# A 512-token value projection as seven block products in place of eight

### What is the reference?

```python
x = x + jax.nn.sigmoid(x @ ple_w_gate[i]) * (p[i] @ ple_w_proj[i])
if i == N_A - 1:
    kv = rmsnorm(x, kv_ln_g) @ w_kv_shared            # [512, 1024] @ [1024, 2048]
    k_sh = kv[..., :MIX_WIDTH]                        # sh_k
    v_sh = kv[..., MIX_WIDTH:]                        # sh_v: [512, 1024] @ [1024, 1024]
...
q, gate = jnp.split(rmsnorm(x, ln_g) @ w_in, [MIX_WIDTH], axis=-1)   # sb_gate, sb_q
```

### What was edited?

sh_v is computed as seven products of 256 tokens by 512 features by 512 columns in place of eight. Four operands are sums or differences of blocks of the weight (t1 to t4), and four of blocks of the activations (`s_f`, in 128 x 1024 elements). POOL forms all of them; ACT and DVE split the activation sums and the weight tiles, the latter one feature tile (128 x 512) at a time. The results are gathered in `v_sh` by ACT and DVE with more reads of the PSUM banks. The new work of POOL begins as soon as 12 tiles of x are there; three of its sums stand ahead of `root`. The four input semaphores of x at the start of the kernel become one.

```diff
+class Fast:
+    SPLITS = ("b11", "t1", "t2", "t3", "b21", "b22", "t4")
+    N = 4 * len(SPLITS)
+    def __init__(self, extra, sums):
+        self.extra, self.sums = extra, sums
+        self.home, self.landed = {}, {}
+    def source(self, j):
+        name, k = self.SPLITS[j // 4], j % 4
+        at = {"t1": "t", "t2": "t", "t3": "b12", "t4": "b21"}.get(name, name)
+        return self.home[at, k // 2][:, k % 2, :], name, k // 2
...
+    s_f = put("s_f", [P, 4, 4, T // 2], 64)
+    s_lo = put("s_lo", [P, 4, 4, T // 2], 64, F32R)
+    s_hi = put("s_hi", [P, 4, 4, T // 2], 0, F32R, of=SG)
+    sv_slots = [nc.alloc_sbuf_tensor_at(f"sv_slot{s}", [P, 2, T], F32, offset=SGM - 4096 + 4096 * s) for s in range(3)] \
+        + [put("sv_slot3", [P, 2, T], 80)]
...
-        Linear("sh_v", w_sh, 8, columns(D, 2 * D), True, A0, items("h_kv")),
+        Linear("sh_v", w_sh, 8, columns(D, 2 * D), True, A0, items("h_kv"), fast=Fast(sv_slots, (s_hi, s_lo))),
...
+            if L.fast:
+                L.lpg = Fast.N // 2
+                loads += [(L, g * L.lpg + j, 1, c0, w) for j in range(L.lpg)]
...
+        if L.fast:
+            L.fast.order = []
+            for name in ("b11", "b12", "b22", "b21"):
+                for p in range(2):
+                    r0, c0 = 4 * (name[1] == "2") + 2 * p, L.groups[name[2] == "2"][0]
+                    src = L.w[r0 * P:(r0 + 2) * P, c0:c0 + T].rearrange("(k p) n -> p k n", p=P)
+                    if name == "b12":
+                        to, landed, need = L.fast.extra[p], (S("b12_in"), 32), None
+                    else:
+                        q = n_stage % 4
+                        to, landed, need = stage[q], (loaded[q], 16 * (n_stage // 4 + 1)), stage_free[q]
+                        j = {"b11": 0, "b22": 20, "b21": 24}[name] + 2 * p + 2
+                        stage_free[q] = L.load0 + j
+                        n_stage += 1
+                    L.fast.home[name, p], L.fast.landed[name, p] = to, landed
+                    L.fast.order.append((name, p, to, src, landed, need))
+                L.fast.home["t", 0], L.fast.home["t", 1] = L.fast.extra[2:4]
+            for j in range(Fast.N):
+                ring_need[L.load0 + j] = L.load0 + (j - 3 if j >= 4 else j // 2 - 1)
+            ring_need[L.load0 + Fast.N] = L.load0 + Fast.N - 2
...
+        def load_fast(L):
+            for name, p, to, src, landed, need in L.fast.order:
+                if need:
+                    sp_.wait_ge(S("lo_ready"), need)
+                if name == "b21":
+                    sp_.wait_ge(S("t_ok"), p + 1)
+                sp_.dma_start(to[:, :, :], src).then_inc(landed[0], 16)
...
-        linear("sh_v")
+        def fast(L):
+            G = L.group0
+            here, there = ps[4 * (G % 2):4 * (G % 2) + 4], ps[4 * (1 - G % 2):4 * (1 - G % 2) + 4]
+            banks = {"a": here[0:2], "b": here[2:4], "c": there[0:2], "d": there[2:4]}
+            hi, lo = L.fast.sums
+            def act(k0, t0):
+                return [tuple(t[:, t0:t0 + T // 2] for t in L.acts[k]) for k in range(k0, k0 + 4)]
+            def total(q):
+                return [(hi[:, q, k, :], lo[:, q, k, :]) for k in range(4)]
+            steps = (("a", act(0, 0)), ("c", total(2)), ("b", total(1)), ("d", total(0)), ("a", act(4, 0)), ("c", total(3)), ("d", act(4, T // 2)))
+            pe.wait_ge(S(group_read[G - 2][0]), group_read[G - 2][1])
+            for n, (to, a) in enumerate(steps):
+                if n == 1:
+                    pe.wait_ge(S(group_read[G - 1][0]), group_read[G - 1][1])
+                    pe.wait_ge(S("s_lo"), 2)
+                if n == 2:
+                    pe.wait_ge(S("s_lo"), 4)
+                if n == 4:
+                    pe.wait_ge(S("first_out"), 4)
+                if n == 5:
+                    pe.wait_ge(S("sums_out"), 8)
+                for k in range(4):
+                    r = L.load0 + 4 * n + k
+                    pe.wait_ge(S("lo_ready"), r + 1)
+                    wh, wl = half_slot(w_hi, r), half_slot(w_lo, r)
+                    for m in range(2):
+                        sl = slice(m * P, (m + 1) * P)
+                        mm = three(banks[to][m][:, :], a[k][0][:, sl], a[k][1][:, sl], wh, wl, k == 0 and n < 4, k == 3,
+                                   seeded=n >= 4)
+                    mm.then_inc(S("ring_used"), 1)
+        fast(lin["sh_v"])
+        pe.wait_ge(S("first_out"), 6)
...
+            if L.fast:
+                src, name, p = L.fast.source(k0)
+                if name[0] == "t":
+                    act.wait_ge(S("t_ok"), {"t1": 1, "t3": 3, "t2": 5, "t4": 7}[name] + p)
+                else:
+                    act.wait_ge(*L.fast.landed[name, p])
+                act.wait_ge(S("ring_used"), ring_need[r])
+                act.activation(half_slot(w_hi, r), src, ACT.Copy).then_inc(S("hi_ready"), 1)
...
+            for j in range(Fast.N):
+                split_to(L.load0 + j)
+                if j == 7:
+                    act.wait_ge(S("ring_used"), L.load0 + 4)
+                    act.wait_ge(S("nrm_ok"), 2)
+                    for m in range(2):
+                        evict(t[:, m, T:D], a[m][:, :], m, "first_out")
+                    for m in range(2):
+                        evict(t[:, 2 + m, 0:T], a[m][:, :], 2 + m, "first_out")
+                if j == 23:
+                    act.wait_ge(S("ring_used"), L.load0 + 20)
+                    for m in range(2):
+                        evict(t[:, m, 0:T], a[m][:, :], m, "first_out")
+        linear("sh_k", None, [nothing] * 3 + [hi_two("h_sb", t) for t in range(3)] + [lambda: (hi_two("h_sb", 3)(), sums_hi((2, 0))()), sums_hi((1, 3))])
...
+                if between:
+                    for n in range(4):
+                        reads(count - 1, [n], i)
+                        split_to(end + 2 + min(n, 1), i)
+                    return
...
+        def sums_lo(qs):
+            def do():
+                for n, q in qs:
+                    dve.wait_ge(S("s_hi"), n)
+                    dve.wait_ge(S("s_ok"), (2, 4, 3, 4)[q])
+                    dve.tensor_tensor(s_lo[:, q, :, :], s_f[:, q, :, :], s_hi[:, q, :, :], ALU.subtract).then_inc(S("s_lo"), 1)
+            return do
+        def fast_tokens(L, t):
+            here, there = ps[4 * (L.group0 % 2):4 * (L.group0 % 2) + 4], ps[4 * (1 - L.group0 % 2):4 * (1 - L.group0 % 2) + 4]
+            b, c, d = here[2:4], there[0:2], there[2:4]
+            def add(to, bank, m, other, sem):
+                dve.scalar_tensor_tensor(to, bank[:, :], nrm[:, m:m + 1], other, ALU.mult, ALU.add).then_inc(S(sem), 1)
+            one, two = slice(0, T), slice(T, D)
+            done = "sums_out"
+            for j in range(Fast.N):
+                split_to(L.load0 + j)
+                if j == 15:
+                    dve.wait_ge(S("ring_used"), L.load0 + 12)
+                    dve.wait_ge(S("first_out"), 4)
+                    for m in range(2):
+                        add(t[:, 2 + m, one], b[m], 2 + m, t[:, 2 + m, one], done)
+                if j == 16:
+                    for m in range(2):
+                        add(t[:, m, two], b[m], m, t[:, m, two], done)
+                if j == 19:
+                    dve.wait_ge(S("ring_used"), L.load0 + 16)
+                    dve.wait_ge(S(done), 2)
+                    for m in range(2):
+                        add(t[:, 2 + m, two], d[m], 2 + m, t[:, 2 + m, one], done)
+                if j == 20:
+                    dve.wait_ge(S(done), 6)
+                    for m in range(2):
+                        add(t[:, 2 + m, two], c[m], 2 + m, t[:, 2 + m, two], done)
+                if j == 27:
+                    dve.wait_ge(S("ring_used"), L.load0 + 24)
+                    for m in range(2):
+                        add(t[:, m, two], c[m], m, t[:, m, two], done)
+            split_to(L.load0 + Fast.N)
+            dve.wait_ge(S("ring_used"), L.load0 + Fast.N)
+            for m in range(2):
+                add(t[:, 2 + m, one], d[m], 2 + m, t[:, 2 + m, one], done)
+        linear("sh_k", normed_to(kT_sh, 1), [nothing, nothing, norm(1, 1e-6, "sh_k")] + [lo_two("h_sb", t) for t in range(3)]
+               + [lambda: (lo_two("h_sb", 3)(), sums_lo(((1, 2), (2, 0)))()), sums_lo(((3, 1), (4, 3)))], between=True)
+        fast_tokens(lin["sh_v"], v_sh)
...
+        def times_gain(q, k0, t0, name):
+            by = gains[:, GAIN[name] + k0:GAIN[name] + k0 + 4].rearrange("p (k o) -> p k o", o=1).to_broadcast([P, 4, T // 2])
+            return pool.tensor_tensor(s_f[:, q, :, :], xT[:, k0:k0 + 4, t0:t0 + T // 2], by, ALU.mult)
+        def total(q, a, b, op):
+            return pool.tensor_tensor(s_f[:, q, :, :], s_f[:, a, :, :], s_f[:, b, :, :], op)
+        def weight_sums(L, first):
+            home, landed = L.fast.home, L.fast.landed
+            def chunk_sum(to, a, b, op, n):
+                pool.tensor_tensor(to[:, :, :], a[:, :, :], b[:, :, :], op).then_inc(S("t_ok"), 1)
```

(121 more changed lines are left out.)

### What does the profiler show before the change?

One profiled execution on the slowest core, in us unless ns is written; L12 is line 12 of the kernel. 1 busy time (PEld: TensorE's weight loads), 2 busy tenths in 40 slices (PEclk: granted clock), 3 DMA queues, 4 the chain that ended last, 5 costly groups with the idle time before them and its releaser, 6 DMA issues.

```text
span 1314.1 us, 17855 instructions
## 1 busy us (share of the span) xinstructions
PE 1295.6 (99%) x6478; PEld 1086.5 (83%) x6478; DVE 758.1 (58%) x1209; ACT 642.3 (49%) x1164; POOL 343.7 (26%) x393
## 2 busy tenths in 40 slices
PE   7999999999999999999999999999999999999998
PEld 6998778788888888888888888889888888888986
DVE  5656889735652226898444653335467335578843
ACT  5379888624432325998244433414234234355632
POOL 2238877400000007773000000000000000668620
PEclk9999999999999999999999999999999999999999
DMA  5332100132232232001323333332332421421121
GB/s 192 84 108 65 45 25 15 53 106 97 81 99 97 99 99 73 17 0 32 112 97 93 87 93 97 96 97 64 87 110 82 135 96 49 129 65 49 33 64 65
DMA packets 70867, 104.66 MB, mean 80 GB/s; under 512 B 3476, under 2 KB 31368, under 8 KB 70664
## 3 DMA queue, kind: packets, MB, share of 16 engines
q1 hardware_dynamic: 69584, 99.44, 24.3%
q0 software_dynamic: 1088, 4.17, 1.1%
q10 hardware_dynamic: 120, 0.05, 0.0%
HBM read 101.55 MB, written 2.10 MB: 79 GB/s over the span
## 4 chain that ended last, share of the span: by engine, by line
PE 89%; DVE 5%; issue 3%; ACT 2%; DMA 1%; SPq 0%; DVEq 0%; POOL 0%; ACTq 0%; POOLq 0%
PE ps L496 24%; PE ps L498 23%; PE ps L497 23%; PE ps L700 3%; PE ps L1006 2%; PE ps L858 2%; PE ps L713 1%; PE ps L950 1%; PE ps L679 1%; PE ps L727 1%; PE ps L848 1%; DVE sp L2086 1%; PE ps L849 1%; PE ps L728 1%; DVE sp_l L2091 1%
## 5 line engine op out<-in xcount | busy, mean ns | idle before, releaser
L1689 DVE TENSOR_TENSOR w_lo<-stage,w_hi 128x1024 fp32r<-128x1024 f32 (+4 forms) x188 | 224.1, 1192 | 415.1 <-ACT w_hi L1108 414.9
L1108 ACT ACTIVATE w_hi<-stage 128x1024 fp32r<-128x1024 f32 (+4 forms) x188 | 191.0, 1016 | 457.2 <-PE ps L498 456.8
L496 PE MATMUL ps<-a0h,w_hi 128*128 128x512 f32 x512 | 204.5, 399 | 1.1 <-DVE q_lo L2273 0.8
L498 PE MATMUL ps<-a0h,w_lo 128*128 128x512 f32 x512 | 199.9, 390 | 0.0
L497 PE MATMUL ps<-a0l,w_hi 128*128 128x512 f32 x512 | 199.5, 390 | 0.0
L2375 POOL TENSOR_TENSOR small<-small 128x16 f32<-128x16 f32 (+2 forms) x14 | 32.3, 2311 | 388.0 <-DVE small L1767 284.4
L496 PE MATMUL ps<-w_hi,a0h 128*128 128x512 f32 (+1 forms) x320 | 121.9, 381 | 0.1
L498 PE MATMUL ps<-w_hi,a0l 128*128 128x512 f32 (+1 forms) x320 | 119.9, 375 | 0.0
L497 PE MATMUL ps<-w_lo,a0h 128*128 128x512 f32 (+1 forms) x320 | 119.8, 374 | 0.0
L496 PEld LDWEIGHTS ps<-a0h,w_hi 128*128 128x128 f32 x512 | 96.2, 188 | 20.5 <-DVE w_lo L1689 1.3
L498 PEld LDWEIGHTS ps<-a0h,w_lo 128*128 128x128 f32 x512 | 96.1, 188 | 20.6
(11 more groups left out here) (330 smaller groups left out, 2840.0 us busy)
## 6 DMA issues: line engine op xcount, KB each, us to landing
stage<-in_a_w_in SPq DMA_DIRECT2D x48, 512.0 KB, 3.7
stage<-in_ple_w_gate SPq DMA_DIRECT2D x16, 512.0 KB, 3.3
stage<-in_w_kv_shared SPq DMA_DIRECT2D x16, 512.0 KB, 3.6
stage<-in_sb_w_in SPq DMA_DIRECT2D x16, 512.0 KB, 3.7
stage<-in_a_w_out SPq DMA_DIRECT2D x16, 512.0 KB, 3.4
stage<-in_b_w_in SPq DMA_DIRECT2D x16, 512.0 KB, 3.7
stage<-in_mla_w_in SPq DMA_DIRECT2D x8, 512.0 KB, 3.9
stage<-in_sb_w_out SPq DMA_DIRECT2D x8, 512.0 KB, 3.4
```

What stands on the lines that cost most here:

```text
L496: pe.matmul(bank, wh, mh, start=start and not seeded, stop=False, skip_group_check=seeded)
L498: return pe.matmul(bank, wl, mh, start=False, stop=stop, skip_group_check=seeded)
L1108: act.activation(slab(w_hi[r % 2], L, nk, w), slab(stage[r % 4], L, nk, w), ACT.Copy).then_inc(S("hi_ready"), 1)
L1689: dve.tensor_tensor(slab(w_lo[r % 2], L, nk, w), slab(stage[r % 4], L, nk, w), slab(w_hi[r % 2], L, nk, w), ALU.subtract)\
```

### How long did it take before?

| | us |
|---|---|
| Median of three runs | 1315.89 (1315.56 to 1316.05) |
| Span of the profiled execution | 1314.1 |
| PE busy over the span | 1295.6 (99%) |
| DVE / ACT / POOL busy over the span | 758.1 / 642.3 / 343.7 |
| 346.5 to 388.0: PE / DVE / ACT / POOL busy | 41.44 / 26.34 / 16.12 / 1.04 |
| 388.3 to 430.0: PE / DVE / ACT / POOL busy | 41.70 / 10.38 / 11.22 / 1.04 |

### What was expected?

TensorE was taken to bound the kernel where the change acts: 1315.9 - 5.4 (fewer matmuls) + 6.7 (wait for the late root) + 0.4 (short VectorE waits) = 1317.6 us, range 1315.0 to 1320.0 us.

### What happened to the run time?

The kernel now needs 1.4% more time.

The changed kernel takes 1334.78 us (median; 1334.31 to 1335.08) beside 1315.97 us for the kernel before. The ratio is 1.0142 (95% interval 1.0128 to 1.0157): 18.8 us slower. The forecast was 1317.6 us, with no change beyond 0.2% as the likeliest outcome.

A forecast was written before the change was run, and what follows sets the result against it.

The forecast's parts named there:

- no change beyond 0.2%: Whole kernel: time within 0.2% of the kernel before, chance 0.58; faster by over 0.2% 0.12, slower 0.30.
- The saving: Value projection: 192 to 168 matmuls, the 24 that go worth 0.227 us each, 5.4 us with TensorE fed.
- The root behind GpSimd's sums: Token norm: root queued behind four GpSimd passes, ending about 365.0; TensorE waits about 6.7 us, eating the whole saving.
- the passes were priced as GpSimd's time alone: Token norm: 2.9 us per 128x1024 GpSimd pass, from 1.41 to 1.70 us for 128x512; four end at about 363.9.
- The weight sums: Value projection: sums should come in time, TensorE being late; 0.4 us allowed for short waits on a nearly full VectorE.
- case for a slower kernel: GpSimd passes of 3.4 us, norm wait of 8.7 us, weight sums and result additions stalling block products another 2 us: 1321 us.

### Why was the prediction wrong?

**Main cause.** While GpSimd ran a pass that reads SBUF, VectorE's instructions with two inputs in SBUF did not get through at their own speed: a sum of squares of 0.68 us took 2.8 us, a split of a weight slab of 1.22 us took 3.35 us. VectorE feeds both the norm and every weight split, so TensorE waited, 8.2 us at one point. The change gave GpSimd sixteen such passes. With all sixteen replaced by pairs of memsets, which read nothing and fill GpSimd for 30.5 us in place of 40.9, VectorE's two-input instructions kept their lengths and the kernel took 1315.97 us against 1334.78, and 1315.94 for the kernel before. With only the eight activation passes added to the unchanged kernel it took 1329.49 us, with the same wait of 8.2 us.

The Trainium skill has the rule behind this, in "SBUF — State Buffer", section "Who interferes with whom": a VectorE instruction with two SBUF inputs contends with a GpSimd instruction that reads SBUF, and not with one that only writes it. The traces agree with it on all three sides. The weight splits `w_lo`, the sums of squares `acc` and the activation splits `a0l`, all with two SBUF inputs, stretch beside reading passes (`a0l` from 0.75 to 2.85 us). With the passes moved behind the norm, two evictions into `kT_sh`, with one input in PSUM, stay at 1.28 us in the middle of a pass. Beside memsets `acc` stays at 0.69 us.

**The saving, right.** In the forecast, 24 matmuls less at 0.227 us were to be worth 5.4 us. With the sums replaced by memsets the value projection took 38.2 us in place of 43.5. In the changed kernel it takes 44.8 us.

**The root behind GpSimd's sums: the mechanism exists, but was not what held this kernel.** Four passes of about 2.9 us were to delay the root, and TensorE to wait 6.7 us. The passes were close to that size (2.27 and 2.73 us). But GpSimd was idle for 3.28 us when the root's input came, because VectorE had the token sums ready 10 us late. The forecast wait showed itself where the activation passes were memsets: a root 2.8 us late (359.81 for 356.99), a wait of 3.75 us on TensorE with some slow matmuls after it, and, with all passes as memsets, a value projection 5.4 us late. That ate the saving of 5.3 us, as forecast, but in a kernel without the reads.

**The step that failed: the passes were priced as GpSimd's time alone.** The forecast let VectorE deliver the token sums and the diagonals at its old speed and gave no reason. The price to the kernel was VectorE's time: the token sums came 10.0 us late and the spreading of the norm 14.2 us late, where 6.7 us were forecast.

**Early passes, left out.** The forecast's sum has nothing for the two passes that run before the last tiles of x are there. They ran from 329.65 to 334.22, beside a sum of squares (2.38 us in place of 0.68) and a split of a weight slab. TensorE then waited 1.52 us for the split, and all that follows is 1.9 us late. With memsets there was no such wait.

**The weight sums: in time, but not free.** The forecast had them ready when they were needed, and so they were: inside the value projection ScalarE, which splits them first, was always released by TensorE and never by GpSimd. But in the key projection's last slabs and in the value projection they meet VectorE again, and there the forecast went wrong a second time for the same reason. Ahead of the value projection two activation splits took 5.71 us in place of 1.41. Its first matmul loses another 3.1 us, and inside it some 6.8 us go around waits of 0.88 and 2.30 us and in a dozen matmuls 0.43 us apart. With the activation passes as memsets and the weight passes real, the kernel took 1326.14 us, 10.2 us above the run where both were memsets. For this stretch the forecast had allowed 0.4 us, and another 2 us in its case for a slower kernel.

**The clock, left out.** After the wait of 8.2 us a dozen matmuls ran 0.43 us apart in place of 0.23, with a granted clock of 0.61 over 360 to 370 us where it had been 1.00: about 2.4 us more, and as much again at 404.78 to 409.63, behind a wait of 2.81 us and around one of 0.88 us. So some waits of TensorE cost more than their length. Others did not: after the wait of 2.30 us at 435.63 the matmuls ran 0.23 us apart.

**The forecast's case for a slower kernel** went in the right direction, with 1321 us for passes of 3.4 us and stalls in the value projection, but through GpSimd's own pace; the measured time lies 14 us beyond it.

### What carries over to other kernels?

Work moved to an idle GpSimd is not free when VectorE stands on the path: count, for every pass that reads SBUF, which VectorE instructions with two SBUF inputs run beside it, and price each at the rest of the pass. The one other order that was tried did not help, as VectorE feeds TensorE there too: with all activation passes moved behind the norm the kernel still took 1331.07 us. The cheap test is to replace the reading passes by writes of the same tile that fill GpSimd about as long. If the time comes back and GpSimd was idle before the work that was late, the cause is the shared access and not the queue.

### What did the runs show of the hardware?

- Under a row of GpSimd passes, VectorE's instructions of 0.68 to 1.22 us with two SBUF inputs all took about as long as one pass (2.4 to 3.4 us), whatever their own length, so many short two-input instructions fare worst. GpSimd lost less: a sum of 128x1024 took 2.40 us at 413.35, with little of VectorE beside it, and 2.73 us beside VectorE. With the activation passes moved behind the norm single sums took up to 3.27 us.
- The diagonal writes, with a single SBUF tensor input, stretched as well: four took 0.88 us before, 4.61 us beside reading passes and 2.05 us beside memsets. So a write-only GpSimd instruction is not free for every VectorE instruction. This fits the same page and section of the Trainium skill, by which a `tensor_scalar` can enter a mode that uses both ports and then contends with any GpSimd instruction; that these four were in that mode no run here shows.
- ScalarE (ACT) was not touched: a copy of a weight slab took 1.06 us at 388.40 with a pass of GpSimd running, as in the kernel before.
